# Group matrices multiplied into the pooling output matrix, the halo's pooling input kept, and row sums of seven squared chunks on GpSimd

**Trace summary.** One profiled execution on the slowest core, in us unless ns is written; L12 is line 12 of the kernel. 1 busy time (PEld: TensorE's weight loads), 2 busy tenths in 40 slices (PEclk: granted clock), 3 DMA queues, 4 the chain that ended last, 5 costly groups with the idle time before them and its releaser, 6 DMA issues.

```text
span 3757.8 us, 60335 instructions; the slowest of 8 cores (3714.2 to 3757.8 us)
## 1 busy us (share of the span) xinstructions
PE 3455.6 (92%) x19351; PEld 1692.4 (45%) x19351; DVE 1705.7 (45%) x3360; ACT 1482.0 (39%) x2989; POOL 565.0 (15%) x548
## 2 busy tenths in 40 slices
PE   7999957888899999999999999999999999999798
PEld 4555523433344444444444444444444444444543
DVE  4776534352335533453345344533453345332443
ACT  4445534332334433443344344434443444242432
POOL 1111130320103110311031103110311031000101
PEclk9999978999999999999999999999999999999899
DMA  9988769789954445444444544455444554454833
GB/s 236 167 159 173 193 145 188 185 171 197 181 186 148 160 153 185 135 163 163 174 147 143 181 165 146 148 181 170 146 149 179 161 157 142 163 155 151 278 135 107
DMA packets 130809, 626.27 MB, mean 167 GB/s; under 512 B 30657, under 2 KB 40426, under 8 KB 71596
## 3 DMA queue, kind: packets, MB, share of 16 engines
q1 hardware_dynamic: 108540, 564.90, 46.1%
q0 software_dynamic: 21968, 57.51, 12.3%
HBM read 636.84 MB, written 91.79 MB: 194 GB/s over the span
## 4 chain that ended last, share of the span: by engine, by line
PE 79%; DMA 8%; DVE 5%; ACT 4%; issue 3%; SPq 1%; POOL 0%; DVEq 0%; ACTq 0%; POOLq 0%
PE ps L436 33%; PE ps L670 21%; PE ps L454 14%; DMA sb<-wscr 5%; PE ps L418 2%; PE ps L446 1%; DMA rec<-sb 1%; DVE sb L1274 1%; DMA sb<-a_rows 1%; ACT sb L773 1%; DMA sb<-wpk 1%; DVE sb L1279 1%; DVE sb L1260 1%; PE ps L616 1%; PE ps L544 1%
## 5 line engine op out<-in xcount | busy, mean ns | idle before, releaser
L436 PE MATMUL ps<-sb 128*128 128x512 bf16 (+1 forms) x6816 | 1457.1, 373 | 60.1 <-DMA sb<-wscr 37.1
L436 PEld LDWEIGHTS ps<-sb 128*128 128x128 bf16 x6816 | 653.1, 99 | 835.0 <-issue 100.1
L670 PE MATMUL ps<-sb 128*128 128x512 bf16 (+1 forms) x4352 | 940.6, 377 | 46.2 <-DVE sb L1279 28.4
L670 PEld LDWEIGHTS ps<-sb 128*128 128x128 bf16 x4352 | 421.8, 100 | 540.7 <-issue 82.1
L454 PE MATMUL ps<-sb 128*128 128x512 bf16 x2704 | 615.2, 385 | 25.0 <-DMA sb<-wscr 11.2
L1302 DVE SCALAR_TENSOR_TENSOR sb<-ps,sb 128x512 f32<-128x512 f32 (+1 forms) x544 | 360.0, 668 | 550.9 <-PE ps L436 445.7
L1279 DVE TENSOR_TENSOR sb<-ps,sb 128x512 f32<-128x512 f32 (+1 forms) x272 | 181.1, 666 | 854.0 <-PE ps L670 717.6
L957 ACT ACTIVATE sb<-sb 128x512 bf16<-128x512 f32 (+1 forms) x544 | 329.4, 610 | 508.8 <-DVE sb L1302 508.6
L780 ACT ACTIVATE sb<-sb 128x512 bf16<-128x512 f32 (+1 forms) x536 | 286.7, 567 | 543.1 <-PE ps L418 259.6
L454 PEld LDWEIGHTS ps<-sb 128*128 128x128 bf16 x2704 | 259.4, 99 | 330.1 <-issue 44.6
L1539 POOL TENSOR_TENSOR sb<-sb 128x512 f32<-128x512 f32 (+1 forms) x136 | 176.2, 1298 | 1499.6 <-DVE sb L1329 1498.7
(11 more groups left out here) (164 smaller groups left out, 2510.0 us busy)
## 6 DMA issues: line engine op xcount, KB each, us to landing
sb<-wscr SPq DMA_DIRECT2D x383, 1024.0 KB, 5.7
sb<-x SPq DMA_DIRECT2D x46, 1024.0 KB, 12.4
wscr<-wpk POOLq DMA_DIRECT2D x45, 1024.0 KB, 17.1
sb<-rec SPq DMA_DIRECT2D x33, 769.0 KB, 7.0
rec<-sb SPq DMA_DIRECT2D x66, 256.0 KB, 8.4
sb<-a_rows SPq DMA_DIRECT2D x66, 256.0 KB, 4.8
out<-sb SPq DMA_DIRECT2D x16, 1024.0 KB, 10.0
sb<-wscr SPq DMA_DIRECT2D x25, 512.0 KB, 4.1
```

The lines of the kernel that those rows point to most:

```text
L436: ins = pe.matmul(ps[:, 0:T], lhsT=wt[:, kc, m * 128:(m + 1) * 128], rhs=rhs[kc][:, 0:T], start=(kc == 0), stop=(kc == n - 1))
L670: ins = pe.matmul(ps[:, 0:T], lhsT=wt[:, kc, :], rhs=h1T[kc][:, 0:T], start=(kc == 0), stop=(kc == 31))
```

**Starting point.**

| | before |
|---|---|
| median of 3 runs | 3764.77 us (3759.3 to 4265.3) |
| profiled execution | 3759.57 us |
| span of its slowest core | 3757.8 us (all cores: 3714.2 to 3757.8) |
| mean granted TensorE clock | 0.968 of full speed |
| TensorE matmul busy | 3455.6 us (92%), 19351 matmuls |
| VectorE busy | 1705.7 us (45%) |
| ScalarE busy | 1482.0 us (39%) |
| GpSimd busy | 565.0 us (15%) |
| share of TensorE in the chain that ended last | 79% |

**Reference program.**

```python
def rmsnorm(x, gain):
    x32 = x.astype(jnp.float32)
    y = x32 * lax.rsqrt(jnp.mean(jnp.square(x32), axis=-1, keepdims=True) + EPS)
    return (y * gain.astype(jnp.float32)).astype(x.dtype)

def pool_mixer(xn, w_in, w_grp, scale, w_out):
    B, S, D = xn.shape
    u = (xn @ w_in).astype(jnp.float32)
...
        mean = (csg[:, hi] - csg[:, lo]) / (hi - lo).astype(jnp.float32)[None, :, None]
...
    y = jnp.concatenate(pooled, axis=-1) - u
    y = jnp.einsum('bsgc,gcd->bsgd', y.reshape(B, S, POOL_GROUPS, POOL_GROUP_WIDTH),
                   w_grp.astype(jnp.float32)).reshape(B, S, D)
    y = y * scale.astype(jnp.float32)
    return y.astype(xn.dtype) @ w_out

def sqrelu_mlp(xn, w1, w2):
    return jnp.square(jax.nn.relu(xn @ w1)) @ w2

def reference(...):
    h = x
    for i in range(DEPTH):
        xn = rmsnorm(h, norm_mix[i])
...
            mix = mlstm_mixer(xn, ...)      # layer 0: gated linear attention, both directions
...
            mix = pool_mixer(xn, ...)       # layer 1
        h = h + mix
        h = h + sqrelu_mlp(rmsnorm(h, norm_mlp[i]), mlp_w1[i], mlp_w2[i])
        gate = jax.nn.sigmoid((rmsnorm(h, norm_ple[i]) @ ple_gate_w[i] + ple_gate_b[i]).astype(jnp.float32))
        h = h + (gate * (p[i] @ ple_w[i]).astype(jnp.float32)).astype(h.dtype)
    return rmsnorm(h, norm_final)
```

**Modification.** The sum of a norm's first seven squared tiles is formed by GpSimd (six adds), for all norms but the mixer norms of layer 1, of the halo and of the first two blocks; TensorE then sums two tiles instead of eight. The scaled group matrices are multiplied into the pooling output matrix once, after the first block of layer 0, and the product is stored over the scratch copy of that matrix; the group stage of each block goes. The halo's pooling input of a block is kept and used as the first 128 tokens of the next block, whose projection, norm and squares then cover 384 tokens.

```diff
+        if it == 0:
+            P += [("fuse",)]
...
-        dump = sb(1024, BF16)
+        dump = rtmp[0].bitcast(BF16)
         rr = sb(8, F32)
...
+        sq_acc = hs[:, 0:512]
+        sq_sum = sb(512, BF16)
...
-        u = [uprev] + sbs(5, 1024, BF16)
+        u = [u_kept[:, 0:1024], u_kept[:, 1024:2048]] + sbs(4, 1024, BF16)
         yT = sbs(8, 512, BF16)
-        zT = sbs(8, 512, BF16)
-        xnP = zT
+        xnP = sbs(8, 512, BF16)
         xnH = sbs(8, 128, BF16)
...
+                uses += [("grp", ("fuse", 1, 7))] + [("po%d" % j, ("fused", j)) for j in range(2)]
...
+        def summed(nid):
+
+            return nid[0] in ("mlp", "ple", "fin") or (nid[0] == "mix0" and nid[1] >= 2)
...
+        def pooled_from(b):
+
+            return 0 if b == 0 else 1
+
+        fuse_slab = [n for n, use in enumerate(uses) if use[1][0] == "fused"]
+        grp_scaled = u_kept.rearrange("p (c w) -> p c w", w=256)
+        grp_f32 = ring[[n for n, use in enumerate(uses) if use[0] == "grp"][0] % 4].bitcast(F32).rearrange("p (c w) -> p c w", w=256)
...
+                if summed(nid):
+                    if c1 == 8:
+                        ps = open_tile(("rb", nid), 7)
+                        pe.wait_ge(*pool_sb.at(("sq_sum", nid)))
+                        pe.matmul(ps[:, 0:T], lhsT=onesb, rhs=sq_sum[:, 0:T], start=True, stop=False)
+                        pe.wait_ge(*act_sb.at(("sq", nid, 7)))
+                        pe.matmul(ps[:, 0:T], lhsT=onesb, rhs=sq[3][:, 0:T], start=False, stop=True
+                                  ).then_inc(psum_full.tick(("sum", nid, 7), ("rb", nid)))
+                    return
                 ps = open_tile(("rb", nid), 7) if c0 == 0 else of(("rb", nid))
...
-                        row_sums(("mix1", pooled), 512, 4 * j, 4 * j + 4)
+                        row_sums(("mix1", pooled), 512 - 128 * pooled_from(pooled), 4 * j, 4 * j + 4)
+
+            def fuse():
+
+                slab()
+                wt = [slab(), slab()]
+                pe.wait_ge(*dve_sb.at(("grp", 7)))
+                for j in range(2):
+                    for r in range(8):
+                        ps = open_tile(("fuse", j, r))
+                        for kc in range(2):
+                            c = r // 2 * 2 + kc
+                            ins = pe.matmul(ps, lhsT=grp_scaled[:, c, (r % 2) * 128:(r % 2 + 1) * 128], rhs=wt[j][:, c, :],
+                                            start=(kc == 0), stop=(kc == 1))
+                        ins.then_inc(psum_full.tick(("fuse", j, r)))
 
             def pool(b):
                 wt = [None, None]
+                c0 = pooled_from(b)
                 for j in range(2):
                     wt[j] = slab()
                     if j == 0:
                         pe.wait_ge(*dve_sb.at(("xn", ("mix1", b), 7)))
-                    for ch in range(4):
-                        token_tile(("pi", b, j, ch), wt[j], xnP, ch, 512)
+                    for ch in range(c0, 4):
+                        token_tile(("pi", b, j, ch), wt[j], xnP, ch - c0, 512)
                         if j == 0 and ch == 1:
-                            to_columns(("mix1", b), rb, 4)
-                        if j == 1 and ch == 0:
+                            to_columns(("mix1", b), rb, 4 - c0)
+                        if j == 1 and ch == 1:
                             row_sums(("halo", b), 128, 0, 4)
-                        if j == 1 and ch == 1:
+                        if j == 1 and ch == 2:
                             row_sums(("halo", b), 128, 4, 8)
...
-                wt = slab()
-                for g in range(4):
-                    pe.wait_ge(*act_free.at(("mean", b, 2 * g)))
-                    pe.wait_ge(*dve_free.at(("mean", b, 2 * g + 1)))
-                    for mo in range(2):
-                        ps = open_tile(("grp", b, 2 * g + mo))
-                        for kc in range(2):
-                            ins = pe.matmul(ps, lhsT=wt[:, g * 2 + kc, mo * 128:(mo + 1) * 128], rhs=yT[2 * g + kc],
-                                            start=(kc == 0), stop=(kc == 1))
-                        ins.then_inc(psum_full.tick(("grp", b, 2 * g + mo)))
                 for j in range(2):
                     wt = slab()
                     if j == 0:
-                        pe.wait_ge(*act_free.at(("grp", b, 7)))
-                    for m in range(4):
-                        feature_tile(("po", b, j * 4 + m), wt, m, zT, 512)
+                        first_pair([("po", b, 0), ("po", b, 1)], wt, yT, 512,
+                                   lambda kc: dve_free.at(("mean", b, kc)) if kc % 2 else act_free.at(("mean", b, kc)))
+                    for m in range(2 if j == 0 else 0, 4):
+                        feature_tile(("po", b, j * 4 + m), wt, m, yT, 512)
                         if j * 4 + m >= 2:
                             row_sums(("mlp", 1, b), 512, j * 4 + m - 2, j * 4 + m - 1)
...
-            def square(nid, c, h, T, ready):
+            def square(nid, c, h, T, ready, t0=0):
                 act.wait_ge(*ready)
                 if c % 4 in last_sq:
-                    act.wait_ge(*psum_full.at(last_sq[c % 4]))
-                last_sq[c % 4] = ("sum", nid, c)
-                act.activation(sq[c % 4][:, 0:T], h[c][:, 0:T], AF.Square).then_inc(act_sb.tick(("sq", nid, c)))
+                    act.wait_ge(*last_sq[c % 4])
+                act.activation(sq[c % 4][:, 0:T], h[c][:, t0:t0 + T], AF.Square).then_inc(act_sb.tick(("sq", nid, c)))
+                last_sq[c % 4] = (pool_sb if summed(nid) and c < 7 else psum_full).at(("sum", nid, c))
...
+            def fuse():
+                for j in range(2):
+                    for g in range(4):
+                        act.wait_ge(*psum_full.at(("fuse", j, 2 * g + 1)))
+                        ins = act.copy(slab_ap(fuse_slab[j])[:, 2 * g, :], of(("fuse", j, 2 * g)))
+                        ins.then_inc(act_free.tick(("fuse", j, 2 * g)))
 
             def pool(b):
+                c0 = pooled_from(b)
                 act.wait_ge(*dve_free.at(("pg", 0, b + 1, 7)))
-                roots(("mix1", b), rb, 512)
-                column_copy(("mix1", b), rcol, 4)
+                roots(("mix1", b), rb, 512 - 128 * c0)
+                column_copy(("mix1", b), rcol, 4 - c0)
                 act.wait_ge(*act_free.at(("rc", ("mix1", b))))
-                for ch in (0, 2):
-                    evac(("pi", b, 0, ch), u[1 + ch][:, 0:512], AF.Copy, scale=rcol[:, ch:ch + 1])
+                if b > 0:
+                    act.wait_ge(*dve_sb.at(("u_kept", b - 1)))
+                for ch in (0, 2)[c0:]:
+                    evac(("pi", b, 0, ch), u[1 + ch][:, 0:512], AF.Copy, scale=rcol[:, ch - c0:ch - c0 + 1])
                 squares(("halo", b), hbuf[(b + 1) % 3], 128, lambda c: pool_sb.at(("h_ple", 0, b + 1, c)))
-                evac(("pi", b, 1, 0), u[1][:, 512:1024], AF.Copy, scale=rcol[:, 0:1])
+                if c0 == 0:
+                    evac(("pi", b, 1, 0), u[1][:, 512:1024], AF.Copy, scale=rcol[:, 0:1])
+                evac(("pi", b, 1, 2), u[3][:, 512:1024], AF.Copy, scale=rcol[:, 2 - c0:3 - c0])
                 roots(("halo", b), rtmp[0], 128)
-                evac(("pi", b, 1, 2), u[3][:, 512:1024], AF.Copy, scale=rcol[:, 2:3])
                 column_copy(("halo", b), rcolH, 1)
                 act.wait_ge(*act_free.at(("rc", ("halo", b))))
                 for j in range(2):
...
                 for m in range(0, 8, 2):
                     act.wait_ge(*psum_full.at(("mean", b, m)))
                     act.copy(yT[m], of(("mean", b, m))).then_inc(act_free.tick(("mean", b, m)))
-                for m in range(8):
-                    evac(("grp", b, m), zT[m], AF.Copy, scale=vecs[:, 8, m:m + 1])
...
+            def fuse():
+                n = fuse_slab[0] - 1
+                dve.wait_ge(*ring_in[n % 4].at(("slab", n)))
+                for c in range(8):
+                    dve.tensor_scalar(grp_scaled[:, c, :], grp_f32[:, c, :], vecs[:, 8, c:c + 1], None, ALU.mult
+                                      ).then_inc(dve_sb.tick(("grp", c)))
+                for j in range(2):
+                    for g in range(4):
+                        dve.wait_ge(*psum_full.at(("fuse", j, 2 * g + 1)))
+                        dve.tensor_copy(slab_ap(fuse_slab[j])[:, 2 * g + 1, :], of(("fuse", j, 2 * g + 1))
+                                        ).then_inc(dve_free.tick(("fuse", j, 2 * g + 1)))
+
             def pool(b):
+                c0 = pooled_from(b)
                 dve.wait_ge(*act_free.at(("rc", ("mix1", b))))
                 for j in range(2):
                     for ch in (1, 3):
                         dve.wait_ge(*psum_full.at(("pi", b, j, ch)))
-                        dve.tensor_scalar(u[1 + ch][:, j * 512:(j + 1) * 512], of(("pi", b, j, ch)), rcol[:, ch:ch + 1], None,
```

(115 more changed lines are left out.)

8 lines of the change are left out of this document (5 added, 3 removed).

**Predicted.** TensorE, busy 92% of the span, was taken to set the time: 123 us removed less 35 added leaves 88, so 3765 - 88 = 3677, put at 3674 us for freed ScalarE; range 3640 to 3718.

**Effect.** New time over old: 0.9705, so faster.

The changed kernel takes 3649.09 us (median; 3646.61 to 3948.42), the kernel before 3762.03 us in the same comparison. The ratio is 0.9705, 95% interval 0.9686 to 0.9725: 113 us, or 3.0%, faster. The highest time of each kernel is of a disturbed run, which the ratio leaves out.

A forecast was written before the change was run, and what follows sets the result against it.

The forecast's parts named there:

- Sums on GpSimd: In 46 norms, two row-sum matmuls on TensorE instead of eight: 276 removed at 0.216 us, 60 us gained.
- Contention and late sums: 276 more adds on GpSimd mostly keep up with TensorE's tiles, but contention and late sums cost 10 us.
- The strongest way to no change: Each of 46 sums waits 1 us more on GpSimd's chain and fusing costs 40 us: about 3740 us.
- Group stage: From its first matmul to the output projection's first, 5.7 us, 1.8 waiting for ScalarE; eight blocks give 45 us.
- further 3 us for ScalarE: The evictions that went also free ScalarE, which moves the forecast from 3677 to 3674 us.
- Kept halo: Two projection tiles dropped in seven blocks, about 24 us; counted as 15 us because scales are needed earlier.
- the shorter sums: In the norm of the pooling input whose halo is kept, shorter sums give 3 us.
- Fusing stage: Runs once: 32 matmuls (7 us), load, evictions and store before the ring is free; costs 20 us.
- The end: Six GpSimd adds, near 1.3 us each, follow the last residual add and replace six short matmuls: costs 5 us.

The follow-up runs named there:

- the first comparison: The changed kernel, with all parts of the change, against the kernel before: 3649.09 us against 3762.03 us, ratio 0.9705.

**Why the prediction was right, and where its terms were off.**

The forecast was 3674 us with a range of 3640 to 3718, faster by over 2% with 0.67. The kernel took 3649.09 us, a gain of 113 us where 91 was forecast. Direction and mechanism were right; the discounts taken off for waits and for the once-only stage were too large. The forecast time was 25 us too long, a fifth of the gain, and the errors mostly went one way, which is why the time came out near the low end of the range.

**Main cause.** The kernel is bound by TensorE, and the change takes matmuls out of its stream. 114.6 us of the gain lie in the seven block periods between the first and the last window-mean stage (2557.8 to 2443.2 us, means over the cores). Each part, undone alone, lengthened those periods: GpSimd's sums by 52.9 us, the fused group matrices by 39.4 us, the kept halo by 26.1 us. They add up to 118.4, the whole within the scatter of some 5 us. Only 6 of the 114.6 us are less waiting: TensorE's waits in these periods were 125.0 us before and 118.6 after.

**Sums on GpSimd.** The forecast was 60 us, six matmuls of 0.216 us in each of 46 norms. In the periods that makes 54.4 us, and 52.9 were measured. In the trace 32 matmuls of 512 columns, each with its weight load, take 6.91 us at a granted clock of 1.00 (2.4 GHz). The page "TensorE: Matmul & The Clock Gate" of the Trainium skill, section "Back-to-back issue gap", has N / 2.4 + 2.5 ns for the isolated gap, an estimate of 216 ns for 512 columns; the trace agrees, with 216 ns. The same section states about 131 ns as the sustained spacing for 512 columns; the streams of this kernel run at 216, and the measurement decides.

**Contention and late sums.** The forecast took off 10 us for GpSimd's adds getting in the way or coming late. For the seven periods this was too much: they lost 1.5 us by it, which the scatter of some 5 us does not tell from nothing, and with TensorE doing the sums and GpSimd adding on the side to no use they took 2494.0 us against 2496.1 without the adds. What the adds cost ahead of these periods, where GpSimd also issues the copies of the weights, was not tested apart. A chain of six takes 7.7 us and is mostly done before TensorE comes to it, because the sum moved behind the next stage's first tiles. The strongest way to no change, 1 us more of waiting in each norm and a fusing stage of 40 us, did not happen: in the periods TensorE waited for GpSimd in one norm only, 3 to 4 us.

**Group stage.** 5.7 us per block, 1.8 of them waiting for ScalarE's evictions, was read from the distance between two stages rather than from the matmuls alone. With the stage put back the periods grew by 5.6 us each and the end by 6.3. The forecast's further 3 us for ScalarE, freed of the evictions, are not seen: apart from the wait for these evictions (13.0 us) and the new one for the scales (4.8), TensorE's waits in the periods added up to 112 us before and 114 after.

**Kept halo.** 15 us and 3 for the shorter sums were forecast, since the scales are needed earlier. The wait is in the trace, 0.7 us in each of seven blocks, 4.8 us in all, but with the halo recomputed the periods grew by 26.1 us, so 8 us more came than was counted. Nearly all of the 27 us of removed matmul time came: the forecast took 9 us off for a wait that cost about 1. TensorE's waits in the periods all together were as long with the halo kept (118.6 us) as with it recomputed (119.6), so the new wait took the place of others.

**Fusing stage.** 20 us were forecast; with the group stage put back alone the part of the kernel ahead of the first window means was 11.6 us shorter, and by the first comparison the stage cost 9 to 14, each with about 5 of uncertainty. TensorE waits 21 us ahead of the fusing on average, and still this is not the cost: the kernel before waits for weights at the next stages (43 us in that part, 52 with the change), and in both a load of 1 MB takes about 37 us to land at that point on core 0, beside four to five copies of weights, against 5.9 over the whole kernel. Late copies are not the cause: no load waited for one, and moving the stage one block later, where the copies are long written, made that part 17 us longer. How much of the cost is the ring's depth and how much the bandwidth stays open.

**The end.** 5 us were forecast for six adds behind the last residual add; with the last norm back on TensorE the end was 7.3 us shorter. The chain was sized well, six adds and the gaps between them take 7.7 us; the error was to set the removed matmuls off against it. On TensorE the sum is complete 0.7 us after the last square, since the matmuls run beside the squares, so removing them gave nothing back.

In sum: 91 forecast, 8 more from the halo, 8 to 9 not lost to contention, 6 to 11 less for the fusing, 2 more lost at the end and 3 not gained on ScalarE, which makes 108 to 114. The cores gained 106 us on average, the slowest of the profiled executions 109.5, the median 113, so agreement within a few us is not more than that.

**What to carry to other kernels.**

Where one engine is busy nearly all the time (92% here) and its stream has a constant step, as in the seven periods, removed instructions were worth their step, and a removed stage was worth the distance from its start to the next one's, waits for evictions included; discounts need a row that shows a wait which would take the gain's place. Work moved to an idle engine was free where it ran beside other stages and cost its whole latency where nothing was left to run beside it, so the last instance of such a norm should stay on the engine that was fast at it: 7.3 us here. A wait of 38 us in front of a new stage is not the price of that stage if the kernel before waits for its slow loads a little later (19 us on the same core); the lengths of whole parts tell.

**What the runs showed of the hardware.**

GpSimd's adds slow VectorE's instructions with two inputs in SBUF. The same 128 x 512 product of VectorE took 0.69 us alone and 1.25 us beside one of GpSimd's residual adds. The timelines of GpSimd and of VectorE where TensorE sums every norm, core 1:

```profile
3686.07 1.26 POOL L1631 TENSOR_TENSOR sb<-sb 128x512 f32<-128x512 f32 x1 [156.18 <-DVE sb L1373]
3688.03 1.27 POOL L1631 TENSOR_TENSOR sb<-sb 128x512 f32<-128x512 f32 x1 [0.70 <-DVE sb L1373]
...
3685.23 0.69 DVE L1373 TENSOR_TENSOR sb<-sb 128x512 f32<-128x512 f32 x1 [0.54 <-ACT sb L1023]
3686.02 0.69 DVE L1386 TENSOR_TENSOR sb<-ps,sb 128x512 f32<-128x512 f32 x1
3686.63 1.25 DVE L1373 TENSOR_TENSOR sb<-sb 128x512 f32<-128x512 f32 x1
3687.99 0.69 DVE L1386 TENSOR_TENSOR sb<-ps,sb 128x512 f32<-128x512 f32 x1
```

The product (L1373) at 3685.23 is over before GpSimd's first add at 3686.07, the one at 3686.63 overlaps it. With one input in PSUM (L1386) an instruction that runs beside such an add stays at 0.69. The last eight products of the kernel, two SBUF inputs each, took 7.46 us in a run where GpSimd made adds of squares beside them, with no use for the result, and 5.39 where it made none. The page "SBUF — State Buffer" of the Trainium skill, section "Who interferes with whom", states that a VectorE instruction with two SBUF inputs contends with a GpSimd instruction that reads SBUF, and one with at most one SBUF input outside the two-port modes does not; both rows agree. That the 252 adds in the seven periods cost nothing there fits with where they stand, mostly beside evictions from PSUM, whose mean did not move (L1302 before 668 ns, L1346 after 667); this link was argued from the rows and not tested by itself.
